# The samples' attention of a transformer layer: dense queries with masks, repeated value columns, four key and value buffers

## The diff under test

The compressed keys of the four samples and two groups of a tile are put into one matrix of 8 x 15 columns and multiplied by one dense query (`qd`), and a mask (`biasC`) is added that leaves each row its own 15 columns. The own keys of all samples and both groups (64 columns) are treated the same way with a wider `biasN`. The compressed and the own values are transposed as whole matrices, so one product reads all of them. The products with cached keys stay as they are. The value products of the cached rows read their 16 columns four times over, into four copies in a whole PSUM bank for each tile, of which the first is used. Keys and values have four buffers, and their loads wait for earlier events. The 16 small transposes of compressed values and the four copies after them, ahead of the prompt's attention, become two transposes and one copy.

```diff
-        biasN = small(2 * NS).rearrange("p (c n) -> p c n", c=2)
...
-        vcS = at(Z, 2048, NCS).rearrange("p (q d) -> p q d", d=P)
+        vcS = at(Z, 2 * P, 8 * NCS).rearrange("p (c d) -> p c d", c=2)
...
-        kbuf = [at(a, 2048).rearrange("p (b g k) -> p b g k", b=4, g=G) for a in (XN, BF)]
-        vbuf = [at(a + 2048, 2048).rearrange("p (b j g d) -> p b j g d", b=4, j=2, g=G) for a in (XN, BF)]
+        KV_AT = (XN, BF, XN + 4096, GA)
+        kbuf = [at(a, 2048).rearrange("p (b g k) -> p b g k", b=4, g=G) for a in KV_AT]
+        vbuf = [at(a + 2048, 2048).rearrange("p (b j g d) -> p b j g d", b=4, j=2, g=G) for a in KV_AT]
...
-            def sample_keys(p):
+            def sample_rows(p):
                 kind, bh = p // 2, p % 2
                 if kind:
-                    e.dma_start(kbuf[bh], A["win_kt"][:, 4 * bh:4 * bh + 4]).then_inc(k_in[bh], 16)
+                    e.wait_ge(k_in[bh], 16 * 8)
+                    e.dma_start(kbuf[p], A["win_kt"][:, 4 * bh:4 * bh + 4]).then_inc(k_in[bh], 16)
+                    e.wait_ge(v_in[bh], 16 * 8)
+                    e.dma_start(vbuf[p], A["win_v"][:, 4 * bh:4 * bh + 4]).then_inc(v_in[bh], 16)
                     return
                 for q in range(8):
-                    e.dma_start(kbuf[bh][:, q // 2, :, q % 2 * PAGE:(q % 2 + 1) * PAGE], A["cache_kt"][pages[8 * bh + q], :, 2]).then_inc(k_in[bh], 16)
-
-            def sample_values(p):
-                kind, bh = p // 2, p % 2
-                if kind:
-                    e.dma_start(vbuf[bh], A["win_v"][:, 4 * bh:4 * bh + 4]).then_inc(v_in[bh], 16)
-                    return
+                    e.dma_start(kbuf[p][:, q // 2, :, q % 2 * PAGE:(q % 2 + 1) * PAGE], A["cache_kt"][pages[8 * bh + q], :, 2]).then_inc(k_in[bh], 16)
                 for q in range(8):
-                    e.dma_start(vbuf[bh][:, q // 2, q % 2], A["cache_v"][pages[8 * bh + q]]).then_inc(v_in[bh], 16)
+                    e.dma_start(vbuf[p][:, q // 2, q % 2], A["cache_v"][pages[8 * bh + q]]).then_inc(v_in[bh], 16)
 
             e.wait_ge(c_pe, 3)
-            sample_keys(0)
-            sample_values(0)
-            e.wait_ge(v_act, 3)
-            sample_keys(1)
-            sample_values(1)
-            for p in range(2, 4):
-                e.wait_ge(y_s, p)
-                sample_keys(p)
-            for p in range(2, 4):
-                e.wait_ge(y_v, p)
-                sample_values(p)
+            sample_rows(0)
+            e.wait_ge(c_act, 6)
+            e.wait_ge(ac_act, 8)
+            sample_rows(1)
+            e.wait_ge(a_m, len(ATT))
+            sample_rows(2)
+            e.wait_ge(a_ye, QH)
+            sample_rows(3)
...
+            e.wait_ge(q_pad, 1)
             for kind in range(2):
-                for g in range(G):
-                    last = tr(bank(3, P, NS, P * (2 * kind + g)), kvq[:, 6 + 4 * kind + g, TP:NT])
+                last = tr(bank(3, P, G * NS, P * kind), vnT[:, kind])
             last.then_inc(v_pe, 1)
             cmp_turn(0)
             e.wait_ge(ac_dve, CMP_SHIFTED[3])
@@ -1183,20 +1191,18 @@
             cmp_turn(2)
             e.wait_ge(c_act, 5)
             for g in range(G):
-                last = tr(bank(2, P, NCP, P * g), vcT[:, NCP * g:NCP * (g + 1)])
+                tr(bank(2, P, NCP, P * g), vcT[:, NCP * g:NCP * (g + 1)])
+            for bh in range(2):
+                c = G * NCP + 8 * NCS * bh
+                last = tr(bank(2, P, 8 * NCS, P * (G + bh)), vcT[:, c:c + 8 * NCS])
             last.then_inc(c_pe, 1)
             cmp_turn(3)
-            e.wait_ge(ac_act, 8)
-            e.wait_ge(c_act, 6)
-            e.wait_ge(v_act, 2)
-            for q in range(16):
-                c = G * NCP + NCS * q
-                last = tr(bank(q // 4, P, NCS, P * (q % 4)), vcT[:, c:c + NCS])
-            last.then_inc(c_pe, 1)
-            e.wait_ge(v_act, 3)
 
             def turn(s):
                 h, i = ATT[s]
+                if s == 0:
+                    e.wait_ge(c_act, 6)
+                    e.wait_ge(v_act, 2)
                 for kind in range(2):
                     e.wait_ge(a_p, 2 * s + kind + 1)
                     if s >= 1:
@@ -1230,18 +1238,18 @@
             def sample_scores(k):
                 if k == 0:
                     for bh in range(2):
-                        for q in range(8):
-                            c = G * NCP + NCS * (8 * bh + q)
-                            last = mm(bank(6, NCS, P, 16 * bh), qs[:, bh, q], kcT[:, c:c + NCS], q == 0, q == 7)
+                        c = G * NCP + 8 * NCS * bh
+                        last = mm(bank(6, 8 * NCS, P, P * bh), qd[:, bh], kcT[:, c:c + 8 * NCS])
                 else:
-                    kind, bh = (k - 1) // 2, (k - 1) % 2
+                    p = k - 1
+                    kind, bh = p // 2, p % 2
                     e.wait_ge(k_in[bh], 16 * (8 + kind))
                     if kind:
                         e.wait_ge(y_m, k - 1)
                     for q in range(8):
-                        mm(bank(4 + bh, PAST), qs[:, bh, q], kbuf[bh][:, q // G, q % G], q == 0, q == 7)
-                    for q in range(8):
-                        last = mm(bank(4 + bh, NS, P, PAST), qs[:, bh, q], kvq[:, 4 + 4 * kind + q % G, TP:NT], q == 0, q == 7)
+                        mm(bank(4 + bh, PAST), qs[:, bh, q], kbuf[p][:, q // G, q % G], q == 0, q == 7)
+                    last = mm(bank(4 + bh, G * NS, P, PAST).rearrange("p (g n) -> p g n", g=G), qd[:, bh],
+                              kvq[:, 4 + 4 * kind:4 + 4 * kind + G, TP:NT])
                 last.then_inc(y_s, 1)
 
             def sample_turn(k):
...
@@ -1251,30 +1259,32 @@
                 b = 2 + k % 2
                 if k == 0:
                     for bh in range(2):
-                        last = tr(bank(b, P, NCS, P * bh), sC2[:, bh])
+                        last = tr(bank(b, P, 8 * NCS, P * bh), sC2[:, bh])
                 else:
                     x = s_S[(k - 1) % 2]
                     for j in range(2):
                         tr(bank(b, P, P, P * j), x[:, P * j:P * j + P])
-                    last = tr(bank(b, P, NS, PAST), x[:, PAST:PAST + NS])
+                    last = tr(bank(b, P, G * NS, PAST), x[:, PAST:NW])
                 last.then_inc(y_t, 1)
 
             def sample_values(k):
+
                 e.wait_ge(y_c_, k + 1)
                 if k == 0:
-                    mm(bank(0, 2 * P), ones, s_PT[1], True, False)
-                    for q in range(16):
-                        last = mm(bank(0, 16, P, 16 * q), vcS[:, q], s_PC[:, 16 * q:16 * q + 16], False, False)
+                    for bh in range(2):
+                        last = mm(bank(bh).rearrange("p (r n) -> p r n", r=REPS), vcS[:, bh],
+                                  s_PC[:, bh].unsqueeze(1).broadcast_to([8 * NCS, REPS, P]), True, False)
                 else:
-                    kind, bh = (k - 1) // 2, (k - 1) % 2
+                    p = k - 1
+                    kind, bh = p // 2, p % 2
                     e.wait_ge(v_in[bh], 16 * (8 + kind))
-                    pt, pn = s_PT[bh], s_PN[bh].rearrange("p (b n) -> p b n", b=4)
+                    y, pt = bank(bh).rearrange("p (r n) -> p r n", r=REPS), s_PT[bh]
                     for q in range(8):
                         for j in range(2):
-                            mm(bank(0, 16, P, P * bh + 16 * q), vbuf[bh][:, q // G, j, q % G], pt[:, P * j + 16 * q:P * j + 16 * q + 16], False, False)
-                    y = bank(0, P, P, P * bh).rearrange("p (b n) -> p b n", b=4)
-                    for g in range(G):
-                        last = mm(y[:, :, 16 * g:16 * g + 16], vnS[:, kind, g], pn[:, :, 16 * g:16 * g + 16], False, True)
+                            c = P * j + 16 * q
+                            mm(y[:, :, 16 * q:16 * q + 16], vbuf[p][:, q // G, j, q % G],
+                               pt[:, c:c + 16].unsqueeze(1).broadcast_to([P, REPS, 16]), False, False)
+                    last = mm(bank(bh, P), vnS[:, kind], s_PN[bh], False, True)
                 last.then_inc(y_v, 1)
 
             e.wait_ge(late_in, 16)
...
-            e.wait_ge(c_pe, 5)
-            for b in range(4):
-                last = e.activation(vcS[:, 4 * b:4 * b + 4].rearrange("p q d -> p (q d)"), bank(b, 512, NCS), ACT.Copy)
-            last.then_inc(v_act, 1)
...
@@ -2461,8 +2467,14 @@
 
             e.wait_ge(late_in, 16)
             e.wait_ge(bs_in, 16 * 16)
-            e.tensor_tensor(biasN.rearrange("p c (b t) -> p c b t", t=TS), seq_t.rearrange("p (c b) -> p c b", c=2).unsqueeze(3).broadcast_to([P, 2, NB, TS]),
-                            biasS[:, PAST:KEYS].unsqueeze(1).unsqueeze(1).broadcast_to([P, 2, NB, TS]), ALU.add)
+            for g in range(G):
+                x = biasN[:, :, NS * g:NS * g + NS].rearrange("p c (b t) -> p c b t", t=TS)
+                link(e.tensor_tensor(x, seq_t.rearrange("p (c b) -> p c b", c=2).unsqueeze(3).broadcast_to([P, 2, NB, TS]),
```

(75 more changed lines are left out.)

## The computation

```python
kc = rmsnorm(compress_blocks(rows[:, :, 0], cmp_pe[0], cmp_w1[0], cmp_w2[0]), k_norm_g)
vc = compress_blocks(rows[:, :, 1], cmp_pe[1], cmp_w1[1], cmp_w2[1])
o_cmp, p_cmp = cmp_attend(q, q_pos, kc, vc, rel_bias)
...
o_slc = slc_attend(q, q_pos, idx, kb, vb, rel_bias)
o_win = win_attend_direct(q, q_pos, win_k, win_v, win_pos, rel_bias)
o = (gates[:, :, 0, :, :, None] * o_cmp + gates[:, :, 1, :, :, None] * o_slc
     + gates[:, :, 2, :, :, None] * o_win)
```

## Baseline

| | us |
|---|---|
| time, median of three runs | 2795.19 (2792.47 to 2798.83) |
| the profiled execution's own time | 2792.59 |
| span of the profile | 2790.8 |
| TensorE busy in the span | 2717.4 (97%) |
| TensorE weight loads busy | 2658.5 (95%) |
| VectorE busy | 1587.8 (57%) |
| ScalarE busy | 1037.6 (37%) |
| GpSimd busy | 121.8 (4%) |
| mean granted TensorE clock | 0.977 |

### Profiler output for the unedited kernel

One profiled execution on the slowest core, in us unless ns is written; L12 is line 12 of the kernel. 1 busy time (PEld: TensorE's weight loads), 2 busy tenths in 40 slices (PEclk: granted clock), 3 DMA queues, 4 the chain that ended last, 5 costly groups with the idle time before them and its releaser, 6 DMA issues. The chain is left out here.

```text
span 2790.8 us, 50732 instructions
## 1 busy us (share of the span) xinstructions
PE 2717.4 (97%) x20849; PEld 2658.5 (95%) x20849; DVE 1587.8 (57%) x2376; ACT 1037.6 (37%) x1781; POOL 121.8 (4%) x141
## 2 busy tenths in 40 slices
PE   7999999999999999998899999999999999999999
PEld 7999999999988778998899999999999999999999
DVE  5345422235444643345988888888888853333322
ACT  4122233233155542223555555555545532222211
POOL 0010000002132010111000000000000000000000
PEclk9999999999799997999999999999999999999999
DMA  6533222233032103452233333333333262323223
GB/s 188 164 93 107 73 87 80 84 118 112 38 124 92 31 31 115 131 161 75 99 119 106 117 116 108 112 117 112 108 119 114 95 255 85 131 86 133 87 85 124
DMA packets 111698, 302.32 MB, mean 108 GB/s; under 512 B 13602, under 2 KB 37026, under 8 KB 108746
## 3 DMA queue, kind: packets, MB, share of 16 engines
q1 hardware_dynamic: 98386, 263.99, 28.9%
q10 hardware_dynamic: 12744, 31.57, 3.8%
q0 software_dynamic: 432, 4.99, 0.4%
HBM read 266.66 MB, written 38.04 MB: 109 GB/s over the span
## 5 line engine op out<-in xcount | busy, mean ns | idle before, releaser
L798 PE MATMUL ps<-comb_hi,u_hi 128*128 128x272 f32 x2144 | 552.2, 290 | 9.4 <-ACT u_hi L1892 5.9
L1892 ACT ACTIVATE u_hi<-arena 128x1024 fp32r<-128x1024 f32 x302 | 320.3, 1061 | 422.8 <-PE ps L798 416.4
L2099 DVE TENSOR_TENSOR w_lo<-w_whole,w_hi 128x1024 fp32r<-128x1024 f32 x146 | 180.4, 1237 | 493.0 <-ACT w_hi L1484 492.7
L798 PE MATMUL ps<-x_hi,w_hi 128*128 128x256 f32 (+1 forms) x2080 | 437.8, 292 | 11.2 <-DVE w_lo L2099 11.2
L2561 DVE TENSOR_TENSOR u_lo<-arena,u_hi 128x1024 fp32r<-128x1024 f32 x302 | 369.7, 1225 | 108.6 <-ACT u_hi L1892 108.2
L798 PE MATMUL ps<-x_lo,w_hi 128*128 128x256 f32 (+1 forms) x2080 | 430.5, 288 | 0.0
L798 PE MATMUL ps<-x_hi,w_lo 128*128 128x256 f32 (+1 forms) x2080 | 430.5, 288 | 0.0
L798 PEld LDWEIGHTS ps<-comb_hi,u_hi 128*128 128x128 f32 x2144 | 404.0, 188 | 11.1 <-ACT u_hi L1892 6.8
L798 PE MATMUL ps<-arena 128*128 128x128 f32 (+14 forms) x2268 | 367.6, 316 | 29.1 <-DMA arena<-in_neg 7.4
L798 PE MATMUL ps<-comb_lo,u_hi 128*128 128x272 f32 x1472 | 379.7, 289 | 0.0
L798 PEld LDWEIGHTS ps<-arena 128*128 128x128 f32 (+5 forms) x2268 | 309.6, 208 | 63.3 <-issue 20.3
(11 more groups left out here) (255 smaller groups left out, 3316.8 us busy)
## 6 DMA issues: line engine op xcount, KB each, us to landing
arena<-in_w_up SPq DMA_DIRECT2D x176, 512.0 KB, 4.2
w_whole<-in_w_proj SPq DMA_DIRECT2D x96, 512.0 KB, 3.6
arena<-in_w_dn SPq DMA_DIRECT2D x64, 384.0 KB, 3.1
arena<-in_w_dn SPq DMA_DIRECT2D x64, 320.0 KB, 2.8
w_whole<-in_w_o SPq DMA_DIRECT2D x32, 512.0 KB, 4.0
act_spill<-arena ACTq DMA_DIRECT2D x44, 272.0 KB, 2.1
arena<-act_spill SPq DMA_DIRECT2D x3, 2992.0 KB, 11.0
w_whole<-in_w1c SPq DMA_DIRECT2D x16, 512.0 KB, 3.4
```

The costliest lines, as they stand in the source:

```text
L798: return e.matmul(out, lhsT, rhs, start=start, stop=stop, skip_group_check=True)
L1892: e.activation(uhi[j % 2], src, ACT.Copy).then_inc(m_hi, 1)
L2099: e.tensor_tensor(wlo[h % 2][:, 0:n], raw[h % SLOTS][:, 0:n], whi_f[h % 2][:, 0:n], ALU.subtract).then_inc(w_lo, 1)
```

## Timing with the edit

Faster: a run takes 1.1% less time than it did.

| | before | after |
|---|---|---|
| median time, us | 2794.32 (4 runs, 2792.47 to 2798.83) | 2766.42 (4 runs, 2761.12 to 2771.82) |
| the profiled execution's own time, us | 2792.59 | 2765.99 |
| its span, us | 2790.8 | 2764.2 |
| TensorE busy, us | 2717.4 (97%) | 2694.1 (97%) |
| mean granted clock | 0.977 | 0.981 |

The ratio on record is 0.9887, with a 95% interval of 0.9869 to 0.9905; the two medians of the table, 27.9 us apart, give 0.9900, inside it. The kernel is about 1% faster, a small gain that is clear of the noise. The two profiled executions differ by 26.6 us in span.

What follows compares the result with a forecast made beforehand. It took TensorE's own work to bound the kernel between 902 and 1094 us. Gains of 28 + 4 + 2 made 34 us, about 20 with a low clock at the end; likeliest 2766 us, range 2755 to 2781.

Steps and rivals of the forecast that it cites:

- narrow products: In the samples' part: paid per weight load, 0.24 us a product at the full clock or 0.45 at a low one.
- the samples' part: From VectorE taking the gates to its eight copies: 69 us becomes 41 at full clock, 55 at today's mean clock.
- the 42 small score products: TensorE work taken out at full clock: 14 compressed score products 3.4 us, 28 own-key score products 6.8 us.
- merging the compressed and own values: TensorE work taken out at full clock: most compressed value products 2.6 us, four own-value products 1.0 us.
- the fourfold reading: Cached value products: costs nothing, as 64 columns take 0.11 us, under the weight load's 0.24.
- the clock of the last 15 us: Samples' part: clock holds over most, perhaps not here, value products alone; low clock at the end: about 20 us total gain.
- The start of the prompt's attention: Ahead of the samples' part, 902.1 to 906.1 us: 16 transposes and the wait for four copies go, 4 us.
- The start of the output projection: After the samples' part: the projection starts at full clock, 2 us gained.
- The buffers: Key and value loads: the new buffers save little, as TensorE seldom waited for them.
- The feared late window rows: Window rows, 4 MB in one burst, arrive late and hold the projection's weights; it starts at 1100 us: 2802 us.

## Looking back

### Why the prediction was right

The prediction was 2766 us in a range of 2755 to 2781; measured were 2766.42 us against 2794.32, 27.9 us faster. That the median met the forecast so closely is partly luck: its terms made 34 us with the full clock and about 20 with a low clock at the end, and 2766 us was put between the two. One term was too small, one was nothing, and a loss of clock that the forecast had not placed made up for part of it.

**Main cause: fewer products, each paid by its weight load.** The forecast said that narrow products cost 0.24 us at the full clock whatever their width, and that TensorE alone bounds the samples' part. That held. The part went from 73.8 to 51.5 us in the profiles, with 256 MATMUL instructions instead of 378. With the 42 small score products put back alone, the kernel took 2776.9 us, and the part 61.6 us: 10.1 us longer than in the changed kernel, where the forecast had put 3.4 + 6.8 = 10.2 us for them. The match is partly luck of the clock. An execution with the changed kernel's TensorE instructions and two buffers, which had the full clock in its first stretch, took 46.9 us for the part, and against it the 42 products cost 14.7 us. The 19 products saved by merging the compressed and own values were not put back by themselves; with the score products put back and the columns read once, the part was 3.4 us shorter than before the change.

**Second cause: the value steps that stand alone kept more of the clock with their columns read four times.** The forecast expected the fourfold reading to be free, and the clock to hold except perhaps over the last 15 us. It was free to 0.07 us: 34 instructions took 4.20 us with 64 columns and 4.13 with 16. With the columns read once, the last two value steps ran at a granted clock of 0.51 and 0.50, which is 1.2 GHz, and took 7.74 us each for the products; read four times, the first of them ran at 1.00 (2.4 GHz) and took 4.20 us, and the last fell to 0.64 and took 6.88. With the transposes and copies ahead of them the two steps took 18.4 us with single reading and 13.4 with fourfold reading: 5.0 us. With the small score products put back in both, it was 18.4 and 13.8. The Trainium skill, page "TensorE: Matmul & The Clock Gate", section "What's actually happening", says that the throttled clock is the default state and that activity releases it. The trace agrees in direction: the same weight loads at the same pace, with four times the columns behind them, kept 1.00 for one step more. Being busy was not enough here, as with the columns read once TensorE was busy for 17.15 of the 18.4 us and stood at 0.50.

**The samples' part: the sum held at the full clock.** The forecast gave 41 us instead of 69 for the stretch from VectorE's reading of the gates to its copies of the result, if the clock is full throughout. The changed kernel took 44.1 us for it (1018.96 to 1063.10), and the execution with two buffers 42.1 (1016.11 to 1058.20), with the last step below the full clock in both. So 28 us became 24.9. The forecast had doubted the clock of the last 15 us, which are value products alone: of their two steps the first kept the full clock, and the last lost 2.7 us (6.88 against 4.20).

**The clock ahead of that stretch: not foreseen.** In the profile of the changed kernel the end of the prompt's attention and the samples' first scores ran at 0.68 and took 16.0 us; the same instructions took 11.4 us at 1.00 in another execution. About 2.6 of these 4.6 us fall before the reading of the gates, where the forecast had no term. The forecast placed a low clock at the end alone.

**The start of the prompt's attention: right kind, sized too small.** The forecast was 4 us, the duration of 16 transposes and the wait for four copies. The first score tile behind them came 7.3 us earlier (909.69 to 902.38 us). The term had left out 1.5 us of idle time before the transposes, and that the score products after the gap ran at half clock (3.54 us against 1.88). In the profiled execution a clock fall two tiles later took 3.1 us back, which left 4.2 us; so in that execution the term met its number by two errors. In three other executions with the same code there, the samples' part began 6.9 to 7.5 us earlier than before the change, at 1008.2 to 1008.9 instead of 1015.7 us. No run put the transposes back; this term is read from the traces.

**The start of the output projection: missed.** The forecast gave 2 us for a projection that starts at full clock. It still starts at 1.2 GHz, after 4.65 us in which TensorE waits for the splitting of its inputs: in both kernels a pair of its instructions took 0.66 us at first and 0.41 later. This term was 0 us.

The profiled gain of 26.4 us at the end of the part is these terms together: 4.2 us ahead of it, 24.9 us behind the reading of the gates, less the 2.7 us by which the stretch up to the gates grew against the kernel before (4.7 to 7.4).

**The buffers.** The forecast said that they save little. With two buffers and the old order of the window's loads the kernel took 2761.0 us in one execution, and TensorE waited for no transfer in the part. The feared late window rows, by which the time would have been 2802 us, did not appear: the changed kernel issued the window's loads of keys at 1010.65 and 1019.02 us, and TensorE did not wait for them.

### What to carry to other kernels

Where fp32 products have so few columns that width doesn't change their time (here 16 and 64 columns both took 0.12 us an instruction), count products, not columns: eight zero-padded products can become one dense product and a mask, which here shortened the chain on TensorE. Where a run of narrow products can't be merged, reading the same columns several times into spare PSUM space was nearly free up to the 64 columns tried here, and it may keep TensorE's clock up. Look for it where such products stand alone: between 256-column ones the clock held without it as long as the small score products were merged too, and fell with those put back (0.77 over the last 12.5 us ahead of the lone value steps, against 1.00 there with the columns read four times). Price a stage at both clocks before you change it, and name the stretches whose clock may differ from execution to execution.

### What the runs showed of the hardware

- The granted clock over the same TensorE instructions differs between executions: 0.68, 0.99 or 1.00 over the end of the prompt's attention and the first sample scores, 16.0 us in the first case and 11.4 in the others. The changed kernel's four times spread over 10.7 us, with mean clocks of 0.98 to 0.983.
- The share of transfers doesn't explain it: the 0.68 stretch had a DMA share of 0.70, and one at 0.99 a share of 0.93.
- Of the narrow value steps that lay between score products of 256 columns, two steps ran at the full clock even with 16 columns read once (52 instructions, scores among them, in 7.74 us, against 7.78 with 64 columns). The same value products alone, with 0.63 us of idle time before them, took 7.74 us for 34 instructions at 0.50, and 4.20 with 64 columns at 1.00.
- A busy TensorE did not keep its clock: over the last two value steps with 16 columns it was busy for 17.15 of 18.40 us and the granted clock was 0.50.
